# Multiplying the identity on PE at three places, and copying one weight item earlier and in halves, in a two-block transformer kernel

## The chip, the cores and the metric

The kernel runs on one core of one Trainium2 chip. The metric is the device time of one execution in microseconds; lower is better. Engines are named as in the profile: PE multiplies matrices (PEld is its weight load), DVE and ACT work elementwise, POOL works beside them, SP issues most transfers.

## The reference

Sequence 256, model width 1024, everything float32. Two blocks run one after the other; cut to what the change touches:

```python
def first_block(x, ...):
    f = _swiglu(_rmsnorm(x, ffn1_pre_g), w_gate, w_up, w_down)   # hidden width 2816
    x = x + 0.5 * _rmsnorm(f, ffn1_post_g)
    h = _rmsnorm(x, mix_pre_g)
    ...                                   # attention of two kinds, heads @ w_out
    x = x + _rmsnorm(heads @ w_out, mix_post_g)
    f = _swiglu(_rmsnorm(x, ffn2_pre_g), ...)
    x = x + 0.5 * _rmsnorm(f, ffn2_post_g)
    return x

def second_block(x, ...):                 # mixer, FFN, mixer, FFN, then a norm
    ...
    return rms_norm(x, final_norm)
```

So there are seven stages: FFN 0, mixer 0, FFN 1, mixer 1, FFN 2, mixer 2, FFN 3.

## The kernel before, in words

All weights stream from HBM once, as items of 1 MB (128 rows of 2048 numbers, `gu_raw`, two slots) and, for the down projections, of 0.5 MB (`dn_raw`, two slots). A float32 product is made of three faster ones: ACT copies each item to a rounded `gu_high` (in `gu_high()`, L1040), DVE subtracts it from the item to give `gu_low` (in `gu_low()`, L1598; in halves in `gu_low_half()`, L1604), and the activations are split in the same way. PE then multiplies high by high, low by high and high by low.

A stage begins with the normed activations. PE transposes `x` with the identity (`transposes`, L457: n is the norm, t the row tile, h the half of the channels) into PSUM banks 4 to 7; ACT writes the scaled rounded part `hT_high` chunk by chunk (`norm_out`, L1094), DVE the rest `hT_low` (`norm_low`, L1648). The first unit of a stage follows these chunks k = 0 to 7 one at a time: `gate_up_first` (L512) in an FFN, `project_first` (L591) in a mixer. Each takes a function that is called before some chunk and holds the last transposes. The row norms join later: ACT squares the rows (`norm`, L1060 and L1063), DVE takes reciprocals (`norm_rows`, L1636), and PE spreads them with two products of the identity (`broadcast_rinv`, L466). In an FFN this stands in the middle of the second item, `gate_up` (L491); that item waits for the whole of its `gu_low` by the semaphore `gu_split`.

Each engine runs its instructions in the order in which they are written, and semaphores tie the engines together. At the very start PE multiplies zeros ten times (L714) until `x` has come. FFN 0 and FFN 1 end with a post norm on DVE (`after_ffn`, L1739 to L1753), and PE's next transposes wait for the `x` that it writes. SP refills a slot when the item before last has been split.

For the second item of FFN 1 ACT copies after all eight `norm_out` chunks, and DVE subtracts after all eight `norm_low` chunks. FFN 2 and FFN 3 have their second item copied after four chunks and subtracted in two halves.

Of the kernel before, what the change touches and what calls it, by code (L numbers as in the profile page):

```python
# [33 lines left out]
P = 128  # L34
# [3 lines left out]
KC = D // P  # L38
# [56 lines left out]
def part_base(kind, n):  # L95

    at = 0
    for k, m in STREAM:
        if (k, m) == (kind, n):
            return at  # L100
        at += FCH if k == "ffn" else MIX_IN[m] + MIX_OUT
    return at

FFN_ITEM = [part_base("ffn", n) for n in range(4)]
# [28 lines left out]
def build(nc, a):  # L134
    with ExitStack() as ctx:
        def sb(name, shape, dtype=F32):
            return ctx.enter_context(nc.sbuf_tensor(name, shape, dtype))
# [16 lines left out]
        ident = sb("ident", [P, P])  # L154
# [13 lines left out]
        def bank(i, n=1):  # L168
            return ps[:, i * 512:(i + n) * 512]
# [147 lines left out]
        def wait_used(engine, g):  # L317

            for f in range(4):
                if FFN_ITEM[f] <= g < FFN_ITEM[f] + FCH:  # L320
                    engine.wait_ge(s["up_ready"], FCH * f + g - FFN_ITEM[f] + 1)
            for m in range(3):
                if MIX_ITEM[m] <= g < MIX_ITEM[m] + MIX_IN[m] + MIX_OUT:
                    engine.wait_ge(s["proj_done"], UNITS[m] + g - MIX_ITEM[m] + 1)
# [12 lines left out]
        def wait_x(engine, p, k):  # L337

            order = (0, 1, 2, 3) if p in (1, 6) else (0, 2, 1, 3)  # L340
            engine.wait_ge(s["x_ready"], 4 * p + order.index(k) + 1)
# [105 lines left out]
        def _(pe):  # L447
            def transposes(n, t, h):

                for c in range(4 * h, 4 * h + 4):
                    if c % 4 == 0 and n == 0:
                        pe.wait_ge(s["x_loaded%d" % h], 16)
                    elif c % 4 == 0:
                        wait_x(pe, n - 1, 2 * t + h)
                    at_ = (c % 2) * SEQ + t * P
                    i = nc.tensor.transpose(bank(4 + c // 2)[:, at_:at_ + P], x[:, t, c * P:(c + 1) * P],  # L457
                                            ident[:, :])
                    if t == 1 and c % 2 == 1:
                        i.then_inc(s["hT_psum"], 1)  # L460

            def broadcast_rinv(k, b):

                pe.wait_ge(s["rinv_ready"], TT * (0, 2, 3, 4, 5, 6)[k] + TT)
                for t in range(TT):
                    i = nc.tensor.matmul(bank(b)[:, t * P:(t + 1) * P],  # L466
                                         st["rinv"][:, t:t + 1].broadcast_to([P, P]), ident[:, :],
                                         start=True, stop=True)
                i.then_inc(s["rB_psum"], 1)
# [27 lines left out]
            def gate_up_first(sl, item, G, n, after_two):  # L497

                if n > 0:  # L500
                    pe.wait_ge(s["gu_split"], item + 1)
                    pe.wait_ge(s["prod_done"], G)
                for k in range(KC):
                    if k == (2 if n else 1):
                        after_two()
                    if n == 0 and k % 2 == 0:
                        pe.wait_ge(*((s["first_low"], k // 2 + 1) if k < 6 else (s["gu_split"], 1)))
                    wait_hT(n, k)
                    for w in range(2):
                        o = (w * KC + k) * P  # L510
                        for pw_, px in PASSES:
                            i = nc.tensor.matmul(bank(2 * w)[:, 0:SEQ], gu[pw_][:, sl, o:o + P], hT[px][:, k, :],  # L512
                                                 start=(pw_, px, k) == (0, 0, 0),
                                                 stop=(pw_, px, k) == (1, 0, KC - 1))
                        if k == KC - 1:
                            i.then_inc(s["gate_ready" if w == 0 else "up_ready"], 1)
# [26 lines left out]
            def ffn(f, n, after_two=None):  # L543
                base, G0 = FFN_ITEM[f], FCH * f
                gate_up_first(base % 2, base, G0, n, after_two)
                gate_up(1, 1 - base % 2, base + 1, G0 + 1, first=n,
                        between=lambda: broadcast_rinv((0, None, 1, None, 3, None, 5)[n], 1))
                down(0, G0, start=True)
                with pe.Fori(1, FCH // 2) as r:
                    for h in range(2):  # L550
                        gate_up(h, (base + h) % 2, r * 2 + (base + h), r * 2 + (G0 + h))
                        down(1 - h, r * 2 + (G0 + h - 1))
                down_last(1, G0 + FCH - 1)
# [161 lines left out]
            pe.wait_ge(s["ident_loaded"], 16)  # L715
            for t in range(TT):
                transposes(0, t, 0)

            def rest_of_x(n):

                transposes(n, 0, 1)
                transposes(n, 1, 1)

            ffn(0, 0, lambda: rest_of_x(0))
            transposes(1, 0, 0)
            transposes(1, 1, 0)
            transposes(1, 0, 1)
# [62 lines left out]
            ffn(1, 2, lambda: transposes(2, 1, 1))  # L790

            transposes(3, 0, 0)
            transposes(3, 1, 0)
            transposes(3, 0, 1)
# [107 lines left out]
            for c in range(4):  # L903
                for first in (True, False):
                    for part in range(2):
                        for q in range(4):
                            j = 4 * c + q
                            rhs = (c_raw[:, part, j, :] if first
                                   else cc(part, j // 8)[:, j % 8, 0:S5_T - 1, :].rearrange("p k m -> p (k m)"))
# [3 lines left out]
                                                 start=part == 0, stop=part == 1)  # L913
# [5 lines left out]
            for c in range(4):  # L919
                for part in range(2):  # L920
                    for b in range(S5_T):
                        for q in range(4):
# [4 lines left out]
                                start=b == 0, stop=b == S5_T - 1)  # L927
# [78 lines left out]
        def _(act):  # L1006
# [28 lines left out]
            def gu_high(g):  # L1035

                if g >= 2:
                    wait_used(act, g - 2)
                act.wait_ge(gu_loaded[g % 2], loaded(g))
                nc.scalar.activation(gu[0][:, g % 2, :], gu_raw[:, g % 2, :], ACT.Copy) \  # L1040
                  .then_inc(s["gu_high"], 1)
# [10 lines left out]
            def norm(n, tiles=range(TT)):  # L1052

                for t in tiles:
                    if n == 0:
                        act.wait_ge(s["x_loaded%d" % t], 16)
                    else:
                        for half in range(2):
                            wait_x(act, n - 1, 2 * t + half)
                    nc.scalar.activation(postw[:, t, :], x[:, t, :], ACT.Square,  # L1060
                                         accum_out=st["ss"][:, t:t + 1]).then_inc(s["sq_done"], 1)
                    act.wait_ge(s["sq_done"], TT * n + t + 1)
                    nc.scalar.activation(st["std"][:, t:t + 1], st["ss"][:, t:t + 1], ACT.Sqrt,  # L1063
                                         scale=1.0 / D, bias=col(COL_EPS)).then_inc(s["std_ready"], 1)
# [25 lines left out]
            def norm_out(n, chunks=range(KC)):  # L1090

                for c in chunks:
                    act.wait_ge(s["hT_psum"], 4 * n + c // 2 + 1)
                    nc.scalar.activation(hT[0][:, c, :], bank(4 + c // 2)[:, c % 2 * SEQ:(c % 2 + 1) * SEQ],  # L1094
                                         ACT.Copy, scale=col(COL_GAIN + n * KC + c)) \
                      .then_inc(s["hT_high"], 1)
# [274 lines left out]
            post_mix_square(2)  # L1371
            post_mix_square(1)
            post_mix_square(3)
            norm_out(2)
            gu_high(FFN_ITEM[1] + 1)
            norm(2)
            dn_high_first(1)

# [213 lines left out]
        def _(dve):  # L1592
            step = Step(s["dve_step"])

            def gu_low(g):

                dve.wait_ge(s["gu_high"], g + 1)
                nc.vector.tensor_tensor(gu[1][:, g % 2, :], gu_raw[:, g % 2, :], gu[0][:, g % 2, :],  # L1598
                                        ALU.subtract).then_inc(s["gu_split"], 1)

            def gu_low_half(g, w):

                ws = slice(w * 1024, w * 1024 + 1024)
                i = nc.vector.tensor_tensor(gu[1][:, g % 2, ws], gu_raw[:, g % 2, ws], gu[0][:, g % 2, ws],  # L1604
                                            ALU.subtract)
                if w == 1:
                    i.then_inc(s["gu_split"], 1)
                return i
# [35 lines left out]
            def norm_low(n, chunks=range(KC)):  # L1644

                for c in chunks:
                    dve.wait_ge(s["hT_high"], KC * n + c // 2 * 2 + 2)
                    nc.vector.scalar_tensor_tensor(  # L1648
                        hT[1][:, c, :], bank(4 + c // 2)[:, c % 2 * SEQ:(c % 2 + 1) * SEQ],
                        col(COL_GAIN + n * KC + c), hT[0][:, c, :], ALU.mult, ALU.subtract) \  # L1650
                      .then_inc(s["hT_low"], 1)
# [348 lines left out]
            dve.wait_ge(s["psq_done"], 6)  # L2000
            gained(1, 3)
            normed_x(1, 3)
            norm_low(2)
            gu_low(FFN_ITEM[1] + 1)
            norm_rows(2)
            next_splits(1)
            ffn(1)
# [554 lines left out]
```

## Time and profile before

| | before |
|---|---|
| three runs | 1110.68, 1112.12, 1113.28 us, median 1112.12 |
| the profiled execution | 1111.99 us, span 1110.2 us |
| mean granted clock of PE | 0.991 |
| PE / DVE / ACT busy | 98% / 69% / 49% of the span |
| the chain that ended last | PE 90%, DVE 4%, ACT 4% |
| HBM read | 187.9 MB, 170 GB/s over the span |

### The profile page before, as it was taken

What the parts mean: (1) busy time and instruction counts of PE and PEld (TensorE: products, weight loads), DVE (VectorE), ACT (ScalarE), POOL (GpSimd) and SP (SyncE); (2) the same over time, 40 slices, a digit from 0 to 9 for tenths busy, and PEclk for the clock granted to TensorE, in tenths of its full rate; (3) what the DMA queues carried; (4) which work ended last, traced back from release to release, by engine and by line L of the source; (5) the groups of instructions that cost most, each with busy time, mean ns of one, the idle gap of its engine ahead of it and who ended that gap; (6) DMA issues with size and microseconds to landing.
All of it is one profiled execution on the core that took longest, in us unless ns stands there. A gap on an engine that the chain in (4) does not pass through costs nothing.

```text
span 1110.2 us, 21270 instructions
## 1 busy us (share of the span) xinstructions
PE 1085.6 (98%) x8510; PEld 1019.6 (92%) x8510; DVE 763.3 (69%) x1023; ACT 547.6 (49%) x699; POOL 209.7 (19%) x222
## 2 busy tenths in 40 slices
PE   8999999899989999998999999999999999999997
PEld 8999999798989999997999999999999899999996
DVE  5756665886679877656775898566558557666664
ACT  6435433667666344345684643344443555443343
POOL 0006000031069995000000497000000000000000
PEclk9999999999999999998999999999999999999999
DMA  7765445242346554452334565554434235545531
GB/s 254 288 244 193 171 175 206 97 166 77 120 153 236 220 193 171 176 205 86 127 146 152 215 222 177 202 188 170 170 120 169 95 115 192 206 170 182 202 145 38
DMA packets 34976, 189.63 MB, mean 171 GB/s; under 512 B 3824, under 2 KB 4592, under 8 KB 18544
## 3 DMA queue, kind: packets, MB, share of 16 engines
q1 hardware_dynamic: 32624, 181.48, 45.4%
q10 hardware_dynamic: 2016, 6.43, 1.7%
q0 software_dynamic: 288, 1.05, 0.3%
q8 instruction: 33, 0.54, 0.2%
q14 instruction: 15, 0.12, 0.0%
HBM read 187.90 MB, written 1.05 MB: 170 GB/s over the span
## 4 chain that ended last, share of the span: by engine, by line
PE 90%; DVE 4%; ACT 4%; issue 1%; DMA 0%; SPq 0%; ACTq 0%; DVEq 0%
PE ps L491 43%; PE ps L538 20%; PE ps L569 10%; PE ps L668 5%; PE ps L512 2%; PE ps L591 2%; DVE gu_low L1598 2%; ACT gu_high L1040 1%; PE ps L457 1%; PE ps L619 1%; PE ps L924 1%; PE ps L955 1%; PE ps L650 1%; ACT hT_high L1094 0%; DMA gu_raw<-in_wgu 0%
## 5 line engine op out<-in xcount | busy, mean ns | idle before, releaser
L491 PE MATMUL ps<-hT_high,gu_high 128*128 128x256 f32 x1344 | 380.4, 283 | 1.2 <-DVE gu_low L1598 1.2
L491 PE MATMUL ps<-hT_high,gu_low 128*128 128x256 f32 x1344 | 380.3, 283 | 0.0
L491 PE MATMUL ps<-hT_low,gu_high 128*128 128x256 f32 x1344 | 380.3, 283 | 0.0
L491 PEld LDWEIGHTS ps<-hT_high,gu_high 128*128 128x128 f32 x1344 | 257.6, 192 | 4.8 <-DVE gu_low L1598 1.4
L491 PEld LDWEIGHTS ps<-hT_low,gu_high 128*128 128x128 f32 x1344 | 257.7, 192 | 3.1
L491 PEld LDWEIGHTS ps<-hT_high,gu_low 128*128 128x128 f32 x1344 | 257.7, 192 | 0.0
L1119 ACT ACTIVATE gu_high<-gu_raw 128x2048 fp32r<-128x2048 f32 x86 | 164.8, 1916 | 127.9 <-PE ps L491 126.7
L1706 DVE TENSOR_TENSOR gu_low<-gu_raw,gu_high 128x2048 fp32r<-128x2048 f32 x85 | 199.9, 2352 | 15.8 <-ACT gu_high L1119 15.7
L1690 DVE TENSOR_TENSOR ffn_s<-scratch,ps 128x256 f32<-128x256 f32 x88 | 36.9, 419 | 165.3 <-PE ps L491 165.3
L1111 ACT ACTIVATE ffn_s<-ffn_s 128x256 f32<-128x256 f32 x88 | 36.8, 418 | 215.1 <-DVE ffn_s L1685 215.0
L1127 ACT ACTIVATE dn_high<-dn_raw 128x1024 fp32r<-128x1024 f32 x84 | 88.9, 1058 | 59.3 <-PE ps L538 59.3
L1710 DVE TENSOR_TENSOR dn_low<-dn_raw,dn_high 128x1024 fp32r<-128x1024 f32 x84 | 113.6, 1352 | 2.2 <-ACT dn_high L1127 2.2
L1598 DVE TENSOR_TENSOR gu_low<-gu_raw,gu_high 128x2048 fp32r<-128x2048 f32 x37 | 85.7, 2316 | 37.0 <-ACT gu_high L1040 37.0
L1040 ACT ACTIVATE gu_high<-gu_raw 128x2048 fp32r<-128x2048 f32 x38 | 72.7, 1914 | 68.9 <-PE ps L569 39.0
L538 PE MATMUL ps<-dn_high,act_high 128*128 128x512 f32 x336 | 105.0, 394 | 0.3 <-DVE act_low L1701 0.2
L538 PE MATMUL ps<-dn_low,act_high 128*128 128x512 f32 x336 | 104.1, 391 | 0.0
L538 PE MATMUL ps<-dn_high,act_low 128*128 128x512 f32 x336 | 103.8, 390 | 0.0
L538 PEld LDWEIGHTS ps<-dn_low,act_high 128*128 128x128 f32 x336 | 63.1, 188 | 14.1
L538 PEld LDWEIGHTS ps<-dn_high,act_low 128*128 128x128 f32 x336 | 63.1, 188 | 13.7
L538 PEld LDWEIGHTS ps<-dn_high,act_high 128*128 128x128 f32 x336 | 57.7, 190 | 8.0 <-issue 0.8
L668 PE MATMUL ps<-gu_high,dn_high 128*128 128x256 f32 x192 | 55.4, 289 | 0.8 <-DVE dn_low L1629 0.7
L569 PE MATMUL ps<-gu_high,hT_high 128*128 128x256 f32 x192 | 55.6, 289 | 0.3 <-DVE gu_low L1598 0.3
(312 smaller groups left out, 1892.4 us busy)
## 6 DMA issues: line engine op xcount, KB each, us to landing
gu_raw<-in_wgu SPq DMA_DIRECT2D x126, 1024.0 KB, 4.8
dn_raw<-in_wdn SPq DMA_DIRECT2D x88, 512.0 KB, 5.2
x<-in_x SPq DMA_DIRECT2D x2, 512.0 KB, 5.3
gu_raw<-in_wgu SPq DMA_DIRECT2D x2, 512.0 KB, 6.2
scratch<-in_glu ACTq DMA_DIRECT2D x1, 1024.0 KB, 6.6
scratch<-in_biasM ACTq DMA_DIRECT2D x1, 1024.0 KB, 5.4
out_x<-scratch SPq DMA_DIRECT2D x4, 256.0 KB, 2.6
s5in<-in_s5in ACTq DMA_DIRECT2D x1, 768.0 KB, 4.2
```

The source lines that it names most:

```text
L491: i = nc.tensor.matmul(bank(4 + 2 * w + h)[:, 0:SEQ], gu[pw_][:, sl, o:o + P], hT[px][:, k, :], start=(pw_, px, k) == (0, 0, 0), stop=(pw_ ...
L538: i = nc.tensor.matmul(bank(2 * t + half), act_s[px][:, h, t * P:(t + 1) * P], dn[pw_][:, h, half * 512:half * 512 + 512], start=start and ...
L569: i = nc.tensor.matmul(unit_bank(v)[:, h * SEQ:(h + 1) * SEQ], lhsT, rhs, start=(pw_, px, k) == (0, 0, 0), stop=(pw_, px, k) == (1, 0, KC ...
L668: i = nc.tensor.matmul(out, oT[px][:, k, t * P:(t + 1) * P], gu[pw_][:, item % 2, k * SEQ:(k + 1) * SEQ], start=(pw_, px, k) == (0, 0, begin),
L1040: nc.scalar.activation(gu[0][:, g % 2, :], gu_raw[:, g % 2, :], ACT.Copy) \
L1111: nc.scalar.activation(sil_s[:, h, :], sil_s[:, h, :], ACT.Silu) \
L1119: nc.scalar.activation(gu[0][:, sl, :], gu_raw[:, sl, :], ACT.Copy) \
L1127: nc.scalar.activation(dn[0][:, 1 - h, :], dn_raw[:, 1 - h, :], ACT.Copy) \
L1598: nc.vector.tensor_tensor(gu[1][:, g % 2, :], gu_raw[:, g % 2, :], gu[0][:, g % 2, :], ALU.subtract).then_inc(s["gu_split"], 1)
L1690: nc.vector.tensor_tensor(prod_s[:, h, :], rB[:, :], up[:, 0:SEQ], ALU.mult) \
L1706: nc.vector.tensor_tensor(gu[1][:, sl, :], gu_raw[:, sl, :], gu[0][:, sl, :], ALU.subtract).then_inc(s["gu_split"], 1)
L1710: nc.vector.tensor_tensor(dn[1][:, 1 - h, :], dn_raw[:, 1 - h, :], dn[0][:, 1 - h, :], ALU.subtract) \
```

## The change

Three groups of products of the identity with itself are put into PE's order: seven after the first transposes of FFN 0, nine after FFN 0, nine after FFN 1. Nothing reads their results: bank 1 and bank 7 are overwritten later. Before FFN 1, ACT now copies the second item between the fourth and the fifth `norm_out` chunk, and DVE subtracts one half of it between the fourth and fifth `norm_low` chunk and the other half after the eighth.

```diff
+            def fill(n, b):
+                for _ in range(n):
+                    nc.tensor.matmul(bank(b)[:, 0:P], ident[:, :], ident[:, :], start=True, stop=True)
...
             for t in range(TT):
                 transposes(0, t, 0)
+            fill(7, 1)
...
             ffn(0, 0, lambda: rest_of_x(0))
+            fill(9, 7)
             transposes(1, 0, 0)
...
             ffn(1, 2, lambda: transposes(2, 1, 1))
+            fill(9, 7)
             transposes(3, 0, 0)
...
             post_mix_square(3)
-            norm_out(2)
+            norm_out(2, range(4))
             gu_high(FFN_ITEM[1] + 1)
+            norm_out(2, range(4, KC))
             norm(2)
...
             normed_x(1, 3)
-            norm_low(2)
-            gu_low(FFN_ITEM[1] + 1)
+            norm_low(2, range(4))
+            dve.wait_ge(s["gu_high"], FFN_ITEM[1] + 2)
+            gu_low_half(FFN_ITEM[1] + 1, 0)
+            norm_low(2, range(4, KC))
+            gu_low_half(FFN_ITEM[1] + 1, 1)
             norm_rows(2)
```

On PE, between the last products of FFN 0 (L526, in the changed file L532) and the first of mixer 0 (L591, L597), there stood before:

```order
L526 MATMUL ps<-dn_low,act_high 128x512
L526 MATMUL ps<-dn_high,act_low 128x512
L457 MATMUL ps<-ident,x 128x128 x12
L591 MATMUL ps<-gu_high,hT_high 128x256
L591 MATMUL ps<-gu_high,hT_low 128x256
```

and now:

```order
L532 MATMUL ps<-dn_low,act_high 128x512
L532 MATMUL ps<-dn_high,act_low 128x512
L466 MATMUL ps<-ident 128x128 x9
L457 MATMUL ps<-ident,x 128x128 x12
L597 MATMUL ps<-gu_high,hT_high 128x256
```

Nine products stand ahead of the twelve transposes, and their line is L466 of the changed file. After FFN 1 it is the same; at the start seven stand behind the first eight transposes.

On ACT, from the last work of mixer 0 to the row norms of FFN 1, there stood before:

```order
L1193 ACTIVATE small<-small 128x1
L1094 ACTIVATE hT_high<-ps,cols 128x256 x8
L1040 ACTIVATE gu_high<-gu_raw 128x2048
L1060 ACTIVATE scratch,small<-x 128x1024
L1063 ACTIVATE small<-small,cols 128x1
```

and now:

```order
L1202 ACTIVATE small<-small 128x1
L1103 ACTIVATE hT_high<-ps,cols 128x256 x4
L1049 ACTIVATE gu_high<-gu_raw 128x2048
L1103 ACTIVATE hT_high<-ps,cols 128x256 x4
L1069 ACTIVATE scratch,small<-x 128x1024
```

The copy of the item moved ahead of the last four chunks. On DVE at the same place there stood before:

```order
L1753 SCALAR_TENSOR_TENSOR x<-scratch,small,x 128x512
L1648 SCALAR_TENSOR_TENSOR hT_low<-ps,cols,hT_high 128x256 x8
L1598 TENSOR_TENSOR gu_low<-gu_raw,gu_high 128x2048
L1636 RECIPROCAL small<-small 128x1 x2
L1623 TENSOR_TENSOR dn_low<-dn_raw,dn_high 128x1024
```

and now:

```order
L1763 SCALAR_TENSOR_TENSOR x<-scratch,small,x 128x512
L1658 SCALAR_TENSOR_TENSOR hT_low<-ps,cols,hT_high 128x256 x4
L1614 TENSOR_TENSOR gu_low<-gu_raw,gu_high 128x1024
L1658 SCALAR_TENSOR_TENSOR hT_low<-ps,cols,hT_high 128x256 x4
L1614 TENSOR_TENSOR gu_low<-gu_raw,gu_high 128x1024
L1646 RECIPROCAL small<-small 128x1 x2
```

One subtraction of 2048 became two of 1024, and the first of them moved ahead of the last four chunks.

## Rows read from the trace of the kernel before

**Rows 1.** The page: busy time, share, instructions of PE.
```profile
PE 1085.6 (98%) x8510; PEld 1019.6 (92%) x8510; DVE 763.3 (69%) x1023; ACT 547.6 (49%) x699; POOL 209.7 (19%) x222
```

**Rows 2.** Busy time by stretch; the column after POOL is the granted clock.
```profile
5.90:9.20 3.30, 0.98 (x9) 0.77 (x8) 1.46 (x4) 2.20 (x6) 0.00 (x0) 1.00 0.96 319
9.30:12.60 3.30, 3.30 (x18) 3.30 (x17) 2.04 (x4) 1.77 (x5) 0.00 (x0) 0.50 1.01 418
...
203.90:207.10 3.20, 2.85 (x14) 2.48 (x13) 2.81 (x6) 2.41 (x6) 0.00 (x0) 0.50 0.00 0
310.70:314.70 4.00, 1.97 (x12) 1.25 (x12) 3.92 (x8) 2.34 (x7) 0.30 (x1) 1.00 0.57 238
...
507.70:514.30 6.60, 5.97 (x27) 5.50 (x27) 4.00 (x8) 2.90 (x7) 0.11 (x1) 0.50 0.01 2
```

**Rows 3.** Timeline of PE where weights wait at the start and after FFN 1.
```profile
9.02 0.36 PE L512 MATMUL ps<-hT_high,gu_high 128*128 128x256 f32 x1 [2.32 <-DVE hT_low L1648]
...
507.11 0.70 PE L457 MATMUL ps<-ident,x 128*128 128x128 f32 x4 [2.34 <-DVE x L1753]
```

**Rows 4.** Chain that ended last, start of the kernel: start, us, what.
```profile
9.02 1.42 PE ps L512 x6
10.45 1.71 PE ps L457 x8
12.15 5.32 PE ps L512 x42
...
20.35 0.44 PE ps L466 x4
20.79 2.87 PE ps L491 x24
```

**Rows 5.** Same chain, before FFN 2.
```profile
616.04 0.87 PE ps L457 x8
```

**Rows 6.** Start of the kernel: timelines of ACT, DVE and SP.
```profile
11.76 0.84 ACT L1094 ACTIVATE hT_high<-ps,cols 128x256 fp32r<-128x256 f32 x2 [0.49 <-PE ps L457]
...
19.46 0.16 DVE L1636 RECIPROCAL small<-small 128x1 f32<-128x1 f32 x1 [1.05 <-ACT small L1063]
...
3.86 0.63 SPq L408 DMA_DIRECT2D gu_raw<-in_wgu  x1
```

**Rows 7.** Transfers of `gu_raw` in the first 20 us, from issue.
```profile
DMA to landing us min/median/max: 4.8/5.5/9.3
```

**Rows 8.** Chain after FFN 0 and after FFN 1.
```profile
202.94 0.45 PE ps L457 x2
...
204.91 3.41 PE ps L591 x18
...
508.17 0.70 PE ps L457 x2
...
510.40 4.17 PE ps L591 x18
```

**Rows 9.** Timeline of DVE after FFN 1.
```profile
511.55 0.74 DVE L1753 SCALAR_TENSOR_TENSOR x<-scratch,small,x 128x512 f32<-128x512 f32 x1
```

**Rows 10.** Before FFN 1: timelines of ACT, DVE and PE.
```profile
313.23 1.57 ACT L1094 ACTIVATE hT_high<-ps,cols 128x256 fp32r<-128x256 f32 x4 [1.63 <-PE ps L457]
316.66 1.57 ACT L1094 ACTIVATE hT_high<-ps,cols 128x256 fp32r<-128x256 f32 x4 [1.87 <-PE ps L457]
318.10 1.93 ACT L1040 ACTIVATE gu_high<-gu_raw 128x2048 fp32r<-128x2048 f32 x1
...
317.53 1.66 DVE L1648 SCALAR_TENSOR_TENSOR hT_low<-ps,cols,hT_high 128x256 fp32r<-128x256 f32 x4 [1.77 <-ACT hT_high L1094]
320.07 2.29 DVE L1598 TENSOR_TENSOR gu_low<-gu_raw,gu_high 128x2048 fp32r<-128x2048 f32 x1 [0.87 <-ACT gu_high L1040]
...
322.41 0.39 PE L491 MATMUL ps<-hT_high,gu_high 128*128 128x256 f32 x1 [1.21 <-DVE gu_low L1598]
```

**Rows 11.** Timeline of DVE before FFN 2, first half of an item.
```profile
616.59 1.23 DVE L1604 TENSOR_TENSOR gu_low<-gu_raw,gu_high 128x1024 fp32r<-128x1024 f32 x1 [1.26 <-ACT gu_high L1040]
```

## The prediction, made before the changed kernel was run

> **What bounds the kernel now.** First the page's busy times: PE is busy for 98% of the span [rows 1], so only two things can make the kernel shorter: PE waiting less, or PE doing the same work at a higher clock. So the next view is busy time by stretch with the granted clock. The clock is full nearly everywhere and half at three places: 9.3 to 12.6, 203.9 to 207.1 and 507.7 to 514.3 us [rows 2]. Half is 1.2 GHz, full 2.4. The timeline of PE shows what came before a fall: an idle stretch of 2.32 us at the start, behind which PE waits for `hT_low`, and one of 2.34 us after FFN 1, where its transposes wait for the `x` of the post norm [rows 3]; FFN 0 ends in the same way. The chain of work that ended last then shows whether the half clock costs anything. It does: in all three stretches the chain runs through PE [rows 4, 8]. Last, the timeline before FFN 1: PE stood 1.21 us for the whole subtraction of its second item [rows 10].
>
> **The added products.** A record of a 128-column float32 product takes 0.44/4 = 0.11 us at the full clock [rows 4], and a product has two. Seven are 14 x 0.11 = 1.5 us, nine are 18 x 0.11 = 2.0 us. The idle stretches are 2.32 and 2.34 us [rows 3], so the products end 0.8 and 0.3 us before PE is wanted. I cost them at nothing; what hides them is the post norm on DVE (at the start, the splits on DVE). They transfer nothing, and behind them in PE's queue stand only transposes and products that were waiting anyway. What they can give is the clock. I work out each place as if it stayed full there.
>
> *Start.* The chain spends 1.42 + 1.71 + 5.32 = 8.45 us on 48 products and eight transposes [rows 4]. At full clock a product takes 2.87/24 = 0.12 us [rows 4] and eight transposes 0.87 us [rows 5]: 5.74 + 0.87, plus some 0.2 for the first product's latency, is 6.8 us. PE would be 1.6 us earlier. But the reciprocals that it spreads next are ready at 19.46 + 0.16 = 19.6 us [rows 6], and the chain has PE there at 20.35 [rows 4], only 0.7 us later. How much earlier can they be? ACT waited 0.49 us for the transposes at 11.76 [rows 6] and was then busy without a break; half a microsecond is what it can gain. The next item, issued at 3.86 us [rows 6], lands up to 9.3 us later [rows 7], at 13.2, which also allows about 0.5 (ACT came to its copy at 13.7). So the reciprocals are ready at 19.1, and the spreading products stand on the chain near 19.3 instead of 20.35. The gain is **1.0 us**, with 0.5 (ACT gains nothing) and 1.6 (PE alone decides) as bounds.
>
> *After FFN 0.* The 18 products of the first chunks take 3.41 us [rows 8]; at full clock 18 x 0.12 + 0.2 = 2.35. The transposes ahead of them were still at full clock (0.45 us for two). The `x` that the next transposes need is ready in time. Gain **1.0 us** (0.9 to 1.1).
>
> *After FFN 1.* Here the half clock came earlier and lasted longer: two transposes took 0.70 instead of 0.45 us, the 18 products 4.17 instead of 2.35 [rows 8]. That is 0.25 + 1.8 = 2.05. The next transposes wait for `x`, ready at 511.55 + 0.74 = 512.29 [rows 9]; PE would come there at 510.15 + 2.2 = 512.35, so this does not cut it. Gain **2.0 us** (1.8 to 2.1).
>
> **The earlier copy.** ACT ends the fourth chunk at 313.23 + 1.45 = 314.7 and would copy until 316.6 (1.93 us [rows 10]). The fifth chunk started at 316.66, when PE's transposes came, so it is not delayed, by a margin of some 0.1 us. The item has long landed: its slot was refilled a whole item earlier. The row norms on ACT come 1.8 us earlier. DVE takes the first half at 316.6 for 1.23 us [rows 11], the same operation in FFN 2 and so starts chunks 5 to 8 at about 317.75 instead of 317.53 [rows 10]: PE is late by about 0.2 us there. They end at 319.3, the second half at 320.5. PE ends its first item at 321.05 + 0.2 = 321.25 and waits for nothing, where it had waited until 322.41 [rows 10]. Gain **1.2 us**, with 0.9 (a delay of 0.5 if ACT slips too) and 1.3 as bounds. What is late next is the broadcast and the activation behind it, which follow PE and move with it.
>
> **The sum against the profiled execution.** That took 1111.99 us (span 1110.2), within 0.2 us of the median of the runs. 1.0 + 1.0 + 2.0 + 1.2 = 5.2 us gives 1106.8 us, if the clock stays full at all three places.
>
> I do not think that it does each time. After the added products PE is not yet at its weights. After FFN 1 the idle stretch begins at 507.11 - 2.34 = 504.8 us [rows 3], the added products end 2.0 us later at 506.8, and the first product of mixer 1 is at 510.40 [rows 8], or 510.15 at full clock. Of 5.6 us without a product 3.4 remain, with waits and twelve transposes in them. FFN 0 ends with the same code. At mixer 0's end a stretch of waits and transposes alone (310.7 to 314.7, 12 records) kept the full clock [rows 2], while at the start a shorter stretch with nine records lost it [rows 2]. So the length of a quiet stretch does not settle it in this one execution, and the three runs before are 2.6 us apart. A fall that comes at the end of the remaining stretch lies wholly on products: at least 3.2 us at half clock [rows 2] costs 1.6 us.
>
> The Trainium skill, "TensorE: Matmul & The Clock Gate", Part 4 (PE-mode transpose), says that transposes do not count as activity of PE in the way products do. By that rule the twelve transposes behind the added products do not hold the clock, and a fall stays possible after FFN 0 and FFN 1. The trace leans to it: the clock stayed at half through the transposes from 508.2 on and rose only after a run of products.
>
> **The rivals.**
>
> *A, no fall.* All three places keep the clock: 1106.8 us. For it: the added products shorten the quiet stretch after an FFN from 5.6 to 3.4 us, and 4.0 us at the end of mixer 0 were survived [rows 2]. Against it: that was one execution.
>
> *B, one fall comes back* (forecast). At one of three stretches (after FFN 0, after FFN 1, end of mixer 0, which the change doesn't touch) the clock falls late and lies on products: 1106.8 + 1.6 = 1108.4 us.
>
> *C, two falls come back*: 1106.8 + 2 x 1.6 = 1110.0 us. The mechanism is that transposes do not hold the clock, so that the 3.4 us behind the added products are quiet at both places, and the half clock then starts on the first products instead of on the transposes. For it: 508.2 to 510.4, at half clock through eight transposes. Against it: the end of mixer 0. The Trainium skill's rule on transposes, cited above, is this rival's.
>
> *D, the products don't act on the clock at all*, and only the copy is left: 1112.0 - 1.2 = 1110.8 us. Against it: after the products of zeros at the start the clock was full [rows 2].
>
> *E, slower.* The added products run at half clock. A record then takes 1.71/8 = 0.214 us [rows 4], nine products 3.85 us, which is 1.5 us more than the 2.34 of cover. PE's transposes come late, and of this about 1.2 us reach the products at each place behind an FFN; at the start seven take 3.0 us, 0.7 more than the cover. 1.2 + 1.2 + 0.6 - 1.2 (copy) = 1.8: 1113.8 us. It decides once a record takes more than 2.34/18 = 0.13 us. Against it: PE comes straight from an FFN at full clock to both places.
>
> **How the numbers follow.** Chances: A 0.22, B 0.42, C 0.18, D 0.08, E 0.04, and 0.06 for something else, mostly between B and D. The forecast is B's time, 1108.4 us. The range from 1106.6 to 1111.2 holds A to D with the scatter of their terms; B's own range is 1107.6 to 1109.3. A difference under 0.2% (2.2 us) is about what a measurement of this kernel can't tell from none. A and B are faster by more than that, C and D lie within it but for a small part, E is at the edge of slower: faster 0.68, same 0.28, slower 0.04.
>
> **What would show it.** In the changed kernel: the granted clock full from 6 us to the end of FFN 0; no half clock between 199 and 209 or between 504 and 516, or one that starts on the first products; the record of the added products 0.11 us long; 18 products of a first unit in 2.2 us instead of 3.4 or 4.2; in FFN 1 no wait of L491 for `gu_low`, and its fifth chunk at most 0.3 us later. The forecast is wrong if the clock falls somewhere new, if the start's gain is eaten by the wait for reciprocals, or if the earlier item copy delays the fifth chunk on ACT.

## The result, and the profile after

The changed kernel took 1107.1 us in the median of 17 runs (1106.69 to 1109.39), the kernel before 1111.3 us on the same chips (1109.99 to 1113.28, one outlier of 2131.78 left out). The ratio is 0.9965 with a 95% interval of 0.9957 to 0.9972: 3.9 us faster, where 3.6 were forecast (1108.4 us against the 1112.0 of the profiled execution). The times come in groups: twelve of the 17 lie between 1106.69 and 1107.33, five between 1108.18 and 1109.39. The profiled execution is one of those five, 1109.16 us with a span of 1107.1, so its trace shows both what the change gives and what is still lost.

First busy time by stretch with the granted clock (the column after POOL), as in [rows 2].

```profile
4.70:18.00 13.30, 11.74 (x99) 11.41 (x99) 9.37 (x16) 9.75 (x19) 0.00 (x0) 1.00 0.98 358
199.60:207.00 7.40, 6.00 (x47) 5.12 (x47) 5.95 (x12) 4.61 (x12) 0.61 (x1) 1.00 0.28 115
...
311.90:318.50 6.60, 5.49 (x26) 5.12 (x25) 4.51 (x9) 4.93 (x10) 4.26 (x14) 0.50 0.23 92
...
506.40:509.80 3.40, 2.04 (x13) 1.26 (x12) 2.52 (x6) 1.85 (x8) 0.00 (x0) 1.00 0.32 128
```

The clock is full at all three places where it was half before. It is half at one new place, 311.9 to 318.5 us: the end of mixer 0 and the start of FFN 1, which had kept it in the execution of before. The last row bears on the rivals: between the end of the added products and the first product of mixer 1 PE had only twelve transposes and waits (the 13th record is the last of an added product), and kept the clock.

The timeline of PE at the added products, and what follows each group:

```profile
6.22 1.73 PE L466 MATMUL ps<-ident 128*128 128x128 f32 x14
9.43 0.35 PE L518 MATMUL ps<-hT_high,gu_high 128*128 128x256 f32 x1 [1.48 <-DVE hT_low L1658]
...
504.31 2.17 PE L466 MATMUL ps<-ident 128*128 128x128 f32 x18
506.81 0.66 PE L457 MATMUL ps<-ident,x 128*128 128x128 f32 x4 [0.33 <-DVE x L1763]
```

They fit: behind an FFN 0.33 us of idle time is left in front of the transposes, at the start 1.48. The chain that ended last, at the places of [rows 4, 8]:

```profile
19.37 0.68 PE ps L472 x4
20.05 2.87 PE ps L497 x24
...
204.18 2.39 PE ps L597 x18
...
509.84 2.39 PE ps L597 x18
```

The 18 products take 2.39 us at both places; they took 3.41 and 4.17. Those of the start that stood at 20.79 are at 20.05. The row above them spreads the reciprocals: it begins at 19.37 where it began at 20.35, but takes 0.68 us where it took 0.44. Last, the copies before FFN 1 on ACT and DVE, as in [rows 10]:

```profile
313.52 1.93 ACT L1049 ACTIVATE gu_high<-gu_raw 128x2048 fp32r<-128x2048 f32 x1
316.95 1.57 ACT L1103 ACTIVATE hT_high<-ps,cols 128x256 fp32r<-128x256 f32 x4 [1.49 <-PE ps L457]
...
315.49 1.22 DVE L1614 TENSOR_TENSOR gu_low<-gu_raw,gu_high 128x1024 fp32r<-128x1024 f32 x1 [0.88 <-ACT gu_high L1049]
317.82 1.66 DVE L1658 SCALAR_TENSOR_TENSOR hT_low<-ps,cols,hT_high 128x256 fp32r<-128x256 f32 x4 [1.11 <-ACT hT_high L1103]
```

The copy is out of the way 1.5 us before the fifth chunk; that chunk is late here because PE's transposes are, at half clock. This execution therefore can't show how much room the copy has at full clock; the fourth place below does. The chain there reads:

```profile
313.58 2.90 PE ps L518 x12
316.48 0.85 PE ps L457 x4
317.33 4.94 PE ps L518 x36
322.27 2.88 PE ps L497 x24
```

So L497 begins at once when L518 ends, the wait of 1.21 us is gone, and all of its gain in this execution is spent on products at half clock.

One more loss stands in the timeline of ACT in mixer 0, where before it had waited for PE:

```profile
303.69 1.91 ACT L1049 ACTIVATE gu_high<-gu_raw 128x2048 fp32r<-128x2048 f32 x1 [1.87 <-DMA gu_raw<-in_wgu]
```

This weight item landed late: the lead over the execution of before was 1.75 us on the chain behind FFN 0 (208.24 against 209.99) and is 1.19 here (303.69 against 304.88). It also opens a longer idle stretch in front of the transposes of FFN 1: PE's timeline has 1.22 us there (at 310.03), and the kernel before had 0.68 (at 311.23).

### The profile page after: what moved, and what is told of

Read it like the earlier page. It is cut to its first block, busy times and chain, and to the rows that moved or that the text cites. A ratio compares the mean times of both kernels' runs of the same rounds, so it can differ in the third digit from the quotient of the medians.

```text
span 1107.1 us, 21371 instructions
## 1 busy us (share of the span) xinstructions
PE 1087.4 (98%) x8560; PEld 1022.1 (92%) x8560; DVE 765.5 (69%) x1024; ACT 547.1 (49%) x699; POOL 214.8 (19%) x222
## 4 chain that ended last, share of the span: by engine, by line
PE 90%; ACT 4%; DVE 4%; DMA 1%; issue 1%; SPq 0%; ACTq 0%; DVEq 0%
PE ps L497 43%; PE ps L544 20%; PE ps L575 10%; PE ps L674 5%; PE ps L518 2%; PE ps L597 2%; DMA gu_raw<-in_wgu 1%; DVE gu_low L1608 1%; ACT gu_high L1049 1%; PE ps L625 1%; PE ps L656 1%; PE ps L638 1%; PE ps L933 1%; PE ps L964 1%; PE ps L457 1%
## 5 line engine op out<-in xcount | busy, mean ns | idle before, releaser
L497 PE MATMUL ps<-hT_high,gu_high 128*128 128x256 f32 x1344 | 380.3, 283 | 0.0
L497 PE MATMUL ps<-hT_high,gu_low 128*128 128x256 f32 x1344 | 380.3, 283 | 0.0
L497 PE MATMUL ps<-hT_low,gu_high 128*128 128x256 f32 x1344 | 380.3, 283 | 0.0
L497 PEld LDWEIGHTS ps<-hT_high,gu_high 128*128 128x128 f32 x1344 | 257.7, 192 | 3.4 <-issue 0.3
L497 PEld LDWEIGHTS ps<-hT_low,gu_high 128*128 128x128 f32 x1344 | 257.7, 192 | 3.1
L497 PEld LDWEIGHTS ps<-hT_high,gu_low 128*128 128x128 f32 x1344 | 257.7, 192 | 0.0
L1716 DVE TENSOR_TENSOR gu_low<-gu_raw,gu_high 128x2048 fp32r<-128x2048 f32 x85 | 203.4, 2393 | 16.6 <-ACT gu_high L1128 16.5
```

The source lines that it names most:

```text
L497: i = nc.tensor.matmul(bank(4 + 2 * w + h)[:, 0:SEQ], gu[pw_][:, sl, o:o + P], hT[px][:, k, :], start=(pw_, px, k) == (0, 0, 0), stop=(pw_ ...
L1716: nc.vector.tensor_tensor(gu[1][:, sl, :], gu_raw[:, sl, :], gu[0][:, sl, :], ALU.subtract).then_inc(s["gu_split"], 1)
```

## The experiments

All are made from the changed kernel and timed beside the kernel before. I kept two theories: that the added products hold the clock and each place gives what the trace of before promised; and the rival that transposes do not hold the clock, so that a late fall returns behind the FFNs.

**The copy alone.** All fills out.

```diff
-            fill(7, 1)
-            fill(9, 7)
-            fill(9, 7)
```

> All added products are out; only the earlier copy in halves before FFN 1 is left. My theory: the copy is worth about 1.2 us by itself, so some 1110.1 us beside 1111.3 before (ratio 0.9989), and the runs scatter as before's do (1110 to 1113), since the clock still falls behind FFN 0 and FFN 1. Rival, that the copy is worth nothing because the fifth chunk comes later by as much as the wait was: 1111.3 us. In the profile: no wait of the second item's products for gu_low, and half clock behind both FFNs.

1109.62 us (1108.43 to 1112.16, 11 runs), ratio 0.9978 (0.9969 to 0.9987). The copy gives more than nothing: 1.4 to 3.4 us by the interval, and the 1.2 us expected (ratio 0.9989) lie just outside it. The clock behind FFN 0 in its profile:

```profile
199.00:204.00 5.00, 3.34 (x15) 2.44 (x13) 4.30 (x6) 3.43 (x6) 0.00 (x0) 1.00 0.33 104
204.40:207.60 3.20, 2.92 (x12) 2.28 (x12) 2.07 (x5) 1.43 (x5) 0.00 (x0) 0.50 0.27 115
```

It fell, but not on products: it rose again at 207.7 us, and the first product of mixer 0 is at 207.97 in PE's timeline. Behind FFN 1 it did not fall in this execution, so even there a fall is not certain. At the start it was at half clock from 9.8 to 16.6 us, and again from 317.0 to 320.4 us, on products of FFN 1. This was the longest of the eleven executions, 1112.16 us.

**The start alone.** The copy as before, no products behind the FFNs.

```diff
-            fill(9, 7)
-            fill(9, 7)
-            norm_out(2, range(4))
+            norm_out(2)
             gu_high(FFN_ITEM[1] + 1)
-            norm_out(2, range(4, KC))
```

(DVE's half is put back in the same way.)

> Only the seven products at the start are left, no copy, nothing behind the FFNs. Theory: the clock is full from the start to the end of FFN 0, the first products of the second item come 0.8 us earlier: 1110.5 us (ratio 0.9993). Rival: in the average execution of the kernel before the clock does not fall at the start at all, so that nothing is gained: 1111.3 us. A loss would show as a fill that ends after the first hT_low, as in the rival of the prediction where the products run at half clock.

1110.94 us (1108.89 to 1112.87, 11 runs), ratio 0.9994 (0.9984 to 1.0004). 0.7 us by the ratio, and not told apart from nothing. The clock fell behind both FFNs:

```profile
201.60:204.70 3.10, 2.95 (x12) 2.19 (x12) 2.07 (x5) 1.40 (x4) 0.00 (x0) 0.50 0.16 69
...
508.80:511.80 3.00, 2.80 (x12) 2.43 (x13) 2.44 (x5) 2.59 (x7) 0.00 (x0) 0.50 0.00 0
```

PE's timeline behind FFN 0:

```profile
201.52 3.03 PE L457 MATMUL ps<-ident,x 128*128 128x128 f32 x12 [2.34 <-DVE x L1760]
204.81 0.37 PE L597 MATMUL ps<-gu_high,hT_high 128*128 128x256 f32 x1 [0.26 <-DVE hT_low L1655]
```

The fall ended at 204.8, just as the products began: it lay on the transposes. From the first transpose to the first product it is 3.29 us, against 204.18 - 201.15 = 3.03 in the changed kernel, so this fall cost 0.3 us where that of before cost 1.0. The same quiet stretch costs more or less by where in it the fall comes. And the clock rose here with nothing but transposes since it fell, as it did in the profile of the copy alone; the prediction had leaned on the trace of before, in which it rose only after products.

**Behind the FFNs alone.** No fill at the start, the copy as before.

```diff
-            fill(7, 1)
-            norm_out(2, range(4))
+            norm_out(2)
             gu_high(FFN_ITEM[1] + 1)
-            norm_out(2, range(4, KC))
```

(DVE's half is put back here too.)

> Only the nine products behind FFN 0 and behind FFN 1 are left, no copy, nothing at the start. Theory: these are the bulk of the gain, about 1.0 + 2.0 us in the profiled execution, somewhat less over many: 1108.5 to 1109.3 us (ratio 0.9975 to 0.9983). Rival, that a fall comes back late behind one of the FFNs in many executions: 1110 us, and a spread of 3 us between runs.

1109.69 us (1108.53 to 1110.76, 11 runs), ratio 0.9985 (0.9976 to 0.9994): 1.7 us, less than the 2.0 to 2.8 expected, though the interval (0.7 to 2.7) takes in most of that. Neither place behind an FFN fell in its profile, and the start, with no added product, kept its clock too. The fall was at the end of mixer 0:

```profile
311.40:318.00 6.60, 5.34 (x24) 4.86 (x24) 3.21 (x7) 2.31 (x7) 3.50 (x15) 0.50 0.36 128
```

**Transposes in place of products.**

```diff
-                for _ in range(n):
-                    nc.tensor.matmul(bank(b)[:, 0:P], ident[:, :], ident[:, :], start=True, stop=True)
+                for _ in range(2 * n):
+                    nc.tensor.transpose(bank(b)[:, 0:P], ident[:, :], ident[:, :])
```

> The changed kernel with each added product replaced by two transposes of the identity, which take the same time on PE (0.11 us a record). Rival of the prediction, the Trainium skill's rule (TensorE: Matmul & The Clock Gate, Part 4) that transposes do not count as activity: the clock falls as before behind both FFNs and at the start, and only the copy is left: about 1110 us. The theory that the trace of the changed kernel suggests, where a stretch with transposes alone kept the full clock behind FFN 1: transposes hold the clock as products do, and the time is that of the changed kernel, 1107.1 us.

1107.74 us (1107.14 to 1110.37, 6 runs), ratio 0.9969 (0.9957 to 0.9981). That can't be told from the changed kernel's, 0.9965, and leaves out the 1110 us expected by the rule. The timeline of PE and the clock of its profile:

```profile
503.29 2.13 PE L466 MATMUL ps<-ident 128*128 128x128 f32 x18
505.79 0.66 PE L457 MATMUL ps<-ident,x 128*128 128x128 f32 x4 [0.37 <-DVE x L1763]
```

```profile
504.00:510.00 6.00, 4.55 (x35) 3.64 (x34) 4.90 (x11) 4.39 (x13) 0.00 (x0) 1.00 0.37 153
506.50:509.80 3.30, 2.28 (x16) 1.84 (x17) 2.56 (x6) 2.48 (x6) 0.00 (x0) 1.00 0.02 5
```

From 503.3 to 508.8 there are transposes alone, 5.5 us of them with gaps of 0.4 to 0.7, and the clock is full; it is full behind FFN 0 and at the start as well. In this kernel float32 transposes hold the clock. The Trainium skill, "TensorE: Matmul & The Clock Gate", Part 4 (PE-mode transpose), has it that the full clock does not engage for transposes. This trace does not bear that out, and the measurement decides.

**All products, no copy.**

```diff
-            norm_out(2, range(4))
+            norm_out(2)
             gu_high(FFN_ITEM[1] + 1)
-            norm_out(2, range(4, KC))
```

(DVE's half is put back here too.)

> All three groups of added products, without the earlier copy. Theory: the second item of FFN 1 waits for gu_low again, 1.2 us: 1108.3 us in executions without a fall of the clock, the median 1108.3 to 1109.0. Rival, after the copy alone came out at twice its 1.2 us: the copy also makes a fall at the end of mixer 0 cheaper or rarer, and without it the median is 1109.5.

1108.76 us (1107.29 to 1110.96, 12 runs), ratio 0.9975 (0.9966 to 0.9984). Against the changed kernel's 0.9965 the copy is worth 0.0010, 1.1 us. Against the 0.9985 of the products behind the FFNs alone, the seven at the start are worth 0.0010 too, and against the 0.9994 of the start alone the products behind the FFNs are worth 0.0019, 2.1 us. The intervals of each pair overlap, so these are the best guesses and not more. Its profile has one fall, from 311.8 to 318.7 us.

**A fourth place.** The changed kernel with

```diff
+            fill(4, 7)
             transposes(2, 0, 0)
             transposes(2, 0, 1)
             transposes(2, 1, 0)
+            fill(4, 1)
             ffn(1, 2, lambda: transposes(2, 1, 1))
```

> The changed kernel with four products of the identity ahead of the first transposes of FFN 1 and four behind them, where the profiled execution of the changed kernel had its only fall of the clock (311.8 to 318.6 us, 2.2 us lost). Theory: the tail of slower executions (1108.2 to 1109.4, 5 of 17) goes, the best stay: median 1106.9, highest 1107.5. Rival: the products stand in the way of the transposes, whose idle stretch ahead is only 1.2 us, and the median rises to 1107.5 or more.

1107.24 us (1106.33 to 1107.93, 6 runs), ratio 0.9957 (0.9945 to 0.9969). Median and highest time are 0.3 and 0.4 us above what was expected. The profile has full clock from 5 us to the end of the last products. PE there:

```profile
309.15 1.06 PE L466 MATMUL ps<-ident 128*128 128x128 f32 x8
310.61 1.32 PE L457 MATMUL ps<-ident,x 128*128 128x128 f32 x8 [0.40 <-DVE x L1765]
...
312.63 1.06 PE L466 MATMUL ps<-ident 128*128 128x128 f32 x8
314.11 0.35 PE L518 MATMUL ps<-hT_high,gu_high 128*128 128x256 f32 x1 [0.43 <-DVE hT_low L1660]
```

0.40 and 0.43 us of idle time are left, so the added products delay nothing. This profile also gives the copy a clean measure, since the clock is full here as it was before. Its chain, and below it that of the start-alone kernel, which has the copy as before and no fall here either:

```profile
314.11 1.66 PE ps L518 x12
...
320.83 2.88 PE ps L497 x24
...
327.18 3.00 PE ps L544 x12
```

```profile
314.60 1.67 PE ps L518 x12
...
322.27 3.13 PE ps L497 x24
...
328.90 3.00 PE ps L544 x12
```

From the first product to the first down projection it is 13.07 us with the copy moved and 14.30 without: 1.23 us. The fifth chunk on ACT and DVE, first with the copy moved and below that without:

```profile
316.03 1.57 ACT L1105 ACTIVATE hT_high<-ps,cols 128x256 fp32r<-128x256 f32 x4
317.15 1.65 DVE L1660 SCALAR_TENSOR_TENSOR hT_low<-ps,cols,hT_high 128x256 fp32r<-128x256 f32 x4
```

```profile
316.52 1.57 ACT L1101 ACTIVATE hT_high<-ps,cols 128x256 fp32r<-128x256 f32 x4 [1.86 <-PE ps L457]
317.39 1.66 DVE L1655 SCALAR_TENSOR_TENSOR hT_low<-ps,cols,hT_high 128x256 fp32r<-128x256 f32 x4 [1.77 <-ACT hT_high L1101]
```

On ACT it starts 1.92 us after the first product in both kernels. With the copy moved ACT has no idle time left in front of it, so the copy just fits. On DVE it starts 3.04 us after the first product instead of 2.79: the half subtraction makes it 0.25 us late.

**Twice as many products** (14, 18, 18).

```diff
-            fill(7, 1)
+            fill(14, 1)
-            fill(9, 7)
+            fill(18, 7)
-            fill(9, 7)
+            fill(18, 7)
```

> The changed kernel with twice the added products (14, 18, 18). They take 3.1 us at the start where 2.3 are free, and 3.95 us behind an FFN where 2.34 are free. Theory: what does not fit is paid: 0.6 at the start, and about 1.0 behind each FFN, where the second group of transposes waits for its x until 3.4 us: 1107.1 + 2.6 = 1109.7 us. Rival, that the excess is hidden by the post norm: 1107.1.

1108.88 us (1108.22 to 1110.47, 10 runs), ratio 0.9975 (0.9965 to 0.9984): 1.8 us above the changed kernel by the medians, 1.1 by the ratios, where 2.6 were expected. Its profile:

```profile
198.96 4.18 PE L466 MATMUL ps<-ident 128*128 128x128 f32 x36
202.97 1.47 PE L457 MATMUL ps<-ident,x 128*128 128x128 f32 x12
205.33 0.35 PE L597 MATMUL ps<-gu_high,hT_high 128*128 128x256 f32 x1 [0.88 <-DVE hT_low L1658]
```

From the first added product to the first product of the mixer it is 6.37 us, against 204.18 - 198.65 = 5.53 in the changed kernel: 0.84 us is paid, and behind FFN 1 it is the same. At the start the second item's products stand at 20.37 us instead of 20.05. What does not fit in the gap is paid; it is no bargain to fill more. No fall at all is in its profile, and its mean clock is 0.998 in most executions, so it may win a part back; that is not shown.

**Four products instead of nine behind the FFNs.**

```diff
-            fill(9, 7)
+            fill(4, 7)
-            fill(9, 7)
+            fill(4, 7)
```

> The changed kernel with four products instead of nine behind FFN 0 and FFN 1 (0.9 us instead of 2.0). Theory: the idle stretch stays 1.5 us long instead of 0.4, and the clock falls in a part of the executions: median 1107.5 to 1108.5, spread wider than the changed kernel's. Rival: any break in the idle stretch is enough, and the time is that of nine products, 1107.1.

1108.21 us (1105.92 to 1110.36, 8 runs), ratio 0.9967 (0.9955 to 0.998). The median and spread are as expected, but the ratio can't be told from nine products'. Its profile has no fall behind an FFN, although 1.45 us of idle time are left there; its one fall is at the start, which this kernel shares with the changed one:

```profile
11.60:14.80 3.20, 3.20 (x17) 3.20 (x16) 2.76 (x7) 2.86 (x6) 0.00 (x0) 0.50 0.85 348
10.14 0.35 PE L518 MATMUL ps<-hT_high,gu_high 128*128 128x256 f32 x1 [2.13 <-DVE hT_low L1658]
```

Here the first chunk came at 10.14 us instead of 9.43, so 2.13 us stayed idle behind the seven products; they do not keep the clock at the start in every execution. The other executions speak against four products: the mean granted clock of four of the eight is 0.993 or 0.994, and none of the changed kernel's 25 is below 0.995. Four products thus lose the clock more often than nine, as expected. How many are needed is left open.

**The changed kernel and the fourth place again, side by side.**

> The changed kernel itself, beside the next one on the same chip. It repeats 1107.1 us in most executions and has a tail of one in three or four at 1108.2 to 1109.4, when the clock falls at the end of mixer 0. Ratio 0.9965. If the tail does not come, it belonged to the earlier chips and not to the kernel.

> The changed kernel with four products ahead of the transposes of FFN 1 and four behind them, a second time, for a direct comparison. Theory: the mean clock is 0.997 to 0.999 in every execution, the highest time is under 1108.2, and the median equals the changed kernel's or is up to 0.3 us lower. Rival: its better ratio (0.9957) was chance, and both kernels show the same tail.

The changed kernel: 1107.38 us (1106.55 to 1108.49, 8 runs), ratio 0.9972 (0.9962 to 0.9983), three of the eight over 1108.3, the profiled one again with its fall at the end of mixer 0 (313.4 to 316.8 us). With the fourth place: 1106.71 us (1106.67 to 1107.32, 5 runs), ratio 0.9966 (0.9952 to 0.9979). Both measurements together: none of 11 executions over 1108 us with the fourth place, 8 of 25 without. By chance alone that would come about once in 28 times. Both profiles of the changed kernel have the fall at that place and neither of the two with the fourth place has one, so the tail very likely belongs to it. It is the best version I have: the medians are 0.7 us apart on this chip, though the intervals of the ratios overlap.

## Why the prediction was right, and where a step missed

- **The added products cost nothing.** Right: 0.11 us a record was forecast, 1.73 and 2.17 us for a group were measured with their last latency, and 0.33 us of cover stayed behind an FFN (0.3 forecast) and 1.48 at the start (0.8 forecast). The double kernel shows the price once they don't fit, 0.84 us a place.
- **Behind FFN 0, 1.0 us.** Right: 3.41 to 2.39 us.
- **Behind FFN 1, 2.0 us.** Right: 4.17 to 2.39, and 0.70 to 0.45 for the first transposes, 2.03 in all.
- **The start, 1.0 us.** Too high: 0.74 us (20.79 to 20.05). The reason given, that ACT and the transfers cut PE's 1.6 us, held: the reciprocals were ready at 19.2 (19.1 forecast), and the spreading products stood on the chain at 19.37, 0.98 us earlier (19.3 and 1.0 forecast). What the sum left out is that these four now come behind a wait, where they take 0.68 us instead of 0.44. The size also varies: where the clock was full at the start, the second item's products stood at 19.78 us (no products added at the start) to 20.57 (the fourth place).
- **The copy, 1.2 us.** Right: 1.23 us between executions with the same clock, 1.1 by the ratios with and without it. At full clock the fifth chunk came no later on ACT and 0.25 us later on DVE (0.2 forecast). What is open is why the copy alone came out at 2.4 us (0.0022); its interval begins at 0.0013.
- **How often the clock falls.** This step missed. I held one returning fall in each execution for the likeliest (1108.4 us), at one of three stretches. The likeliest was none: 17 of the 25 executions of the changed kernel are between 1106.55 and 1107.42, beside the 1106.8 us that I gave to case A. In the seven other profiles with at least nine products or their equal in transposes behind both FFNs, and in the changed kernel's, there is no fall at any of the 16 places. I had let the Trainium skill's rule on transposes weigh on both places; in the run with transposes in place of products they held the clock themselves, and in two profiles it rose behind transposes alone.
- **The third stretch.** Named rightly, and its 1.6 us lie between the two prices measured. At the end of mixer 0, which the change leaves as it was, the fall is in both profiles of the changed kernel, and 8 of its 25 executions are in the tail that filling this place removed. In the first profile it is 15.20 us from the first product to the down projection (313.58 to 328.78) against 13.07, a cost of 2.1 us, because the half clock lasted over 6.6 us instead of the 3.2 that I took. In the second, where it lasted from 313.4 to 316.8, it is 14.32 us (313.28 to 327.60), a cost of 1.3. Why it falls in one execution and not in another is open. Of the ten profiles with nothing added there it falls in six. Where a late weight item makes the idle stretch ahead of the transposes longer (0.93 to 1.76 us) it falls in five of seven, and where it is 0.68 us in one of three, which is too few to settle it.

So the median came out 1.3 us under the forecast, within the range, nearer to case A. That the gain agrees so well (3.6 forecast, 3.9 measured) is in part luck. The 5.2 us were added up from one execution in which the clock fell at all three places, and a fall was then taken off that most executions of the changed kernel don't have; but the kernel before does not have all three falls each time either, and the average of what the change removes is smaller than 5.2. The rival on the other side, products at half clock, was never seen behind an FFN: PE comes there from products at full clock.

## What to carry to other kernels

Where PE is the bound, look for stretches at half clock in the granted clock by stretch, and for the quiet stretch of PE ahead of each; fill the idle time with work that nobody reads, and only as much as fits between the last product and the arrival of the data. One execution shows only the falls that it had: a quiet stretch that kept its clock once (here the end of mixer 0) may be the next one's loss, so fill all stretches of that kind. A wait that ends on a large copy goes away when the copy is moved ahead of work whose input isn't there yet, if the engine is free again before that input comes.

## What the runs showed that I had not expected

- Float32 transposes through PE held the full clock for 5.5 us with short gaps, without one product between them.
- The same quiet stretch fell in one execution and not in the next: the end of mixer 0 in both profiles of the changed kernel but not in that of before, and behind FFN 1 without added products in two profiles of three. Single-execution costs of the clock therefore scatter by 1 to 2 us here, and the kernel before by 4.4 (1109.01 to 1113.44 over 28 executions).
- In this kernel the first transfers set the start: the first chunk's products began at 9.02, 9.43, 10.14 and 10.76 us in four executions. Even with full clock throughout, two executions of the kernel with the fourth place had the second item's products at 20.07 and 20.57 us, a difference as large as most of what the edit at the start gives.
